# Scale and shift applied while the transpose is copied out, gate weights applied to the keys: a hybrid encoder layer on eight cores

## The chip, the cores and the metric

One Trainium2 chip, all eight of its cores. Each core runs the same program on its own quarter of one of the two sequences. The metric is the device time in microseconds of the slowest core. Names of engines: PE is TensorE, ACT is ScalarE, DVE is VectorE, POOL is GpSimd, SP is SyncE, which here only starts transfers.

## The reference

One layer of a bidirectional encoder: an RMS norm with a scale and a shift per column, one projection that feeds windowed attention and a two-direction mLSTM, an output projection, and a feed-forward network. What the change touches is the first line and the chunk states of the mLSTM:

```python
hmix = rms_norm(x, g_norm1) * (1.0 + scale1) + shift1
proj = hmix @ w_in
q_a, k_a, v_a, q_m, k_m, v_m, o_m, gates = jnp.split(proj, IN_SPLITS, axis=-1)
...
w = jnp.exp(a - a_max[..., None])
kv_c = jnp.einsum('bchs,bchsk,bchsv->bchkv', w, kc, vc)
n_c = jnp.einsum('bchs,bchsk->bchk', w, kc)
...
c_new = decay[..., None, None] * c_st + inj[..., None, None] * kv
n_new = decay[..., None] * n_st + inj[..., None] * nn
```

The sequence has 8192 rows of 1024 columns, the mLSTM 4 heads of 128 and chunks of 128 rows.

## The kernel before

The program has four stages with a fence between them: the modulation vectors and the cast of the input weights; the passes; the output projection, under which the weights of the feed-forward network are loaded and cast; and the feed-forward network.

A core makes five passes, each over 18 tiles of 128 rows (16 of its quarter or of another quarter, and a tile on either side). The first three passes ("slot") only carry the mLSTM state through other quarters; the fourth ("F") is the forward direction with attention, the fifth ("B") the backward direction. A pass has four kinds of work, written as generators and interleaved: T makes a normed tile and transposes it, A projects a pair of tiles, B is the mLSTM of a pair (two chunks), C the attention.

T (`make_hmix_tile`, `gen_T`): ACT squares the tile and sums (L594), DVE and POOL make the reciprocal root (L580, L582), DVE multiplies by it and by the broadcast scale (L598), POOL adds the broadcast shift and rounds to bf16 (L600), POOL multiplies the two outer tiles by a flag (L603), PE transposes eight blocks into one PSUM bank (L608), and ACT copies them out in one instruction (L946, or L951 for an outer tile). Scale and shift lie along the free axis there, so each takes a whole 128x1024 tile. B (`gen_B`): PE transposes the keys of a chunk (L843) and ACT copies them out (L845); POOL multiplies the values by the gate weight of each row (L848); PE makes keys times values (L907); POOL decays the state (L910), DVE adds (L912).

A small planner (`Prog`) sets the order. It goes through the operations with a cost for each, starts the one that could start first by these costs, and looks at most WINDOW unstarted operations ahead on each engine. The order on each engine is fixed by it before the program runs. A buffer is one unit for it, so an instruction that writes a buffer waits on a semaphore for the one before that wrote any part of it, on its own engine too (but not on PE):

```python
            if d.isdma or dma or d.eng != eng:
                keep.append(d)
            elif eng in self.SAME_RAW:
                keep.append(d)
```

## Time and profile before

| | us |
|---|---|
| median of 3 runs | 2245.46 |
| fastest run | 2241.97 |
| profiled execution, its own time | 2254.95 |
| span of its slowest core, the one shown | 2253.4 |
| spans of the eight cores | 2224.2 to 2253.4 |

The span is the time from the first to the last instruction of one core. In the profiled execution the modulation stage ends at about 168 us, the passes at 1413 us, the output projection at 1741 us. The passes' borders (388, 558, 733 and 1161 us) are read from the few instructions that hand the state of one pass to the next (L1012 and L1007). Around such a border the two passes overlap, and the first tiles of a pass are made before it.

### The profile page before, as it was taken

The numbers are of one execution on the slowest core, as the hardware profiler recorded it, in microseconds if no ns is written. First come the engines' busy times: TensorE is split into PE (matmuls) and PEld (weight loads), VectorE is DVE, ScalarE is ACT, GpSimd is POOL, SyncE is SP. The second block draws the span as 40 slices with busy tenths as digits, with TensorE's granted clock in tenths as the row PEclk, the third lists the DMA queues.
The fourth block names the chain that finished last, engine by engine and source line by source line (L and its number), as shares of the span: only waits on it lengthen the run. The fifth ranks groups of instructions, "written<-read, shape, count | busy, mean of one in ns | idle before, by whom it ended". The sixth has DMA issues, their size and how long they took to land.

```text
span 2253.4 us, 38016 instructions; the slowest of 8 cores (2224.2 to 2253.4 us)
## 1 busy us (share of the span) xinstructions
PE 1525.0 (68%) x11072; PEld 1013.3 (45%) x11072; DVE 1014.6 (45%) x1904; ACT 953.9 (42%) x2004; POOL 823.6 (37%) x706
## 2 busy tenths in 40 slices
PE   4743666656666777776767776243443999999998
PEld 1312434434434555555544554011111777766665
DVE  0013565655556666665657765322442222222222
ACT  0004675666656566665666664122111222222211
POOL 0006566565566455565663543011241011111100
PEclk9876797787788899899879777566676999999999
DMA  8982111111111111110211100798873001111100
GB/s 248 319 253 76 57 57 57 57 57 57 57 57 56 56 58 43 43 43 34 72 34 41 53 24 20 217 284 247 260 232 106 20 19 39 38 38 39 38 20 20
DMA packets 79098, 199.66 MB, mean 89 GB/s; under 512 B 9392, under 2 KB 13488, under 8 KB 78768
## 3 DMA queue, kind: packets, MB, share of 16 engines
q1 hardware_dynamic: 78896, 197.24, 28.1%
q8 instruction: 94, 1.54, 0.3%
q14 instruction: 108, 0.88, 0.1%
HBM read 163.66 MB, written 33.55 MB: 88 GB/s over the span
## 4 chain that ended last, share of the span: by engine, by line
PE 46%; DMA 12%; issue 11%; ACT 11%; DVE 10%; POOL 6%; SPq 3%; DVEq 0%; ACTq 0%; POOLq 0%
PE psum L1213 14%; PE psum L629 8%; PE psum L620 7%; PE psum L1229 7%; DMA arena<-w_fi 3%; DMA arena<-w_main 3%; DMA arena<-w_fo 3%; SPq L386 2%; PE psum L1140 2%; DMA arena<-w_mod 2%; ACT arena L946 2%; DVE arena L651 2%; PE psum L608 1%; POOL arena L600 1%; POOL arena L695 1%
## 5 line engine op out<-in xcount | busy, mean ns | idle before, releaser
L620 PE MATMUL psum<-arena 128*128 128x258 bf16 (+1 forms) x2048 | 320.4, 302 | 78.4 <-ACT arena L689 12.9
L1213 PE MATMUL psum<-arena 128*128 128x256 bf16 x2816 | 316.6, 277 | 21.4 <-ACT arena L1204 21.4
L582 POOL TENSOR_TENSOR arena<-arena 128x1 f32<-128x1 f32 (+1 forms) x154 | 104.0, 677 | 573.7 <-DVE arena L580 537.6
L629 PE MATMUL psum<-arena 128*128 128x512 bf16 (+1 forms) x912 | 251.4, 428 | 82.5 <-ACT arena L831 35.1
L1213 PEld LDWEIGHTS psum<-arena 128*128 128x128 bf16 x2816 | 279.0, 99 | 58.3 <-issue 22.6
L620 PEld LDWEIGHTS psum<-arena 128*128 128x128 bf16 x2048 | 206.8, 108 | 143.8 <-issue 103.1
L600 POOL TENSOR_TENSOR arena<-arena 128x1024 bf16<-128x1024 f32 x90 | 213.1, 2368 | 116.0 <-DVE arena L598 85.1
L651 DVE SCALAR_TENSOR_TENSOR arena<-arena 128x256 bf16<-128x256 f32 x224 | 188.1, 841 | 116.6 <-ACT arena L649 98.7
L629 PEld LDWEIGHTS psum<-arena 128*128 128x128 bf16 x912 | 90.7, 112 | 193.7 <-issue 151.0
L1219 DVE TENSOR_TENSOR arena<-psum,arena 128x256 bf16<-128x256 f32 x176 | 74.7, 425 | 220.1 <-PE psum L1213 154.0
L1218 ACT ACTIVATE arena<-psum 128x256 f32<-128x256 f32 x176 | 67.5, 384 | 233.2 <-PE psum L1213 224.9
L639 ACT ACTIVATE arena<-psum,arena 128x256 f32<-128x256 f32 x224 | 125.5, 562 | 86.8 <-PE psum L620 35.4
L1229 PE MATMUL psum<-arena 128*128 128x512 bf16 x704 | 153.2, 379 | 7.3 <-DVE arena L1219 7.3
L642 DVE SCALAR_TENSOR_TENSOR arena<-psum,arena 128x256 f32<-128x256 f32 x224 | 107.2, 479 | 112.3 <-ACT arena L639 50.4
L598 DVE SCALAR_TENSOR_TENSOR arena<-arena 128x1024 f32<-128x1024 f32 x90 | 136.0, 1511 | 28.1 <-POOL arena L582 16.9
L444 ACT CAST arena<-arena 128x704 bf16<-128x704 f32 (+1 forms) x37 | 31.9, 863 | 235.6 <-DMA arena<-w_main 139.9
L495 PE MATMUL psum<-arena 128*128 128x512 f32 x192 | 95.5, 658 | 52.2 <-DMA arena<-w_mod 49.9
L695 POOL TENSOR_TENSOR arena<-arena 128x1024 bf16<-128x1024 f32 x48 | 114.8, 2391 | 37.5 <-DVE arena L580 12.2
L446 POOL CAST arena<-arena 128x704 bf16<-128x704 f32 (+1 forms) x22 | 20.9, 948 | 278.7 <-DMA arena<-w_main 155.8
L649 ACT ACTIVATE arena<-arena 128x256 f32<-128x256 f32 x224 | 92.4, 416 | 65.7 <-DVE arena L645 39.6
L608 PE MATMUL psum<-arena 128*128 128x128 bf16 x720 | 68.7, 248 | 73.9 <-POOL arena L603 43.2
L645 DVE SCALAR_TENSOR_TENSOR arena<-psum,arena 128x256 f32<-128x256 f32 x224 | 107.9, 482 | 19.2 <-DVE arena L642 0.9
(136 smaller groups left out, 2466.3 us busy)
## 6 DMA issues: line engine op xcount, KB each, us to landing
arena<-xp SPq DMA_DIRECT2D x106, 512.0 KB, 4.1
arena<-w_mod SPq DMA_DIRECT2D x12, 2048.0 KB, 19.1
arena<-w_fi SPq DMA_DIRECT2D x64, 352.0 KB, 6.5
arena<-w_main SPq DMA_DIRECT2D x16, 736.0 KB, 13.3
arena<-w_fo SPq DMA_DIRECT2D x44, 256.0 KB, 5.5
x_s<-arena SPq DMA_DIRECT2D x16, 512.0 KB, 5.3
arena<-x_s SPq DMA_DIRECT2D x16, 512.0 KB, 3.9
out<-arena SPq DMA_DIRECT2D x16, 512.0 KB, 2.6
```

Source lines behind the costliest of these rows:

```text
L582: P.op("pool", lambda e: e.tensor_tensor(out=ssq_ap, in0=ssq_ap, in1=mhalf.ap[:, 0:n], op=ALU.pow), reads=[ssq_tile, mhalf], writes=[ssq_t ...
L598: P.op("dve", lambda e: e.scalar_tensor_tensor(out=t1.ap, in0=xt.ap, scalar=st.ap[:, 0:1], in1=Ab.ap, op0=ALU.mult, op1=ALU.mult), reads=[ ...
L600: P.op("pool", lambda e: e.tensor_tensor(out=hm.ap, in0=t1.ap, in1=Bb.ap, op=ALU.add), reads=[t1, Bb], writes=[hm], c=2.4)
L620: P.op("pe", lambda e, kc=kc: e.matmul(pt.ap[:, 0:n], lhsT=Wb.ap[:, kc, col0:col0 + 128], rhs=hp.ap[:, kc, off:off + n], start=(kc == 0), ...
L629: P.op("pe", lambda e, kc=kc: e.matmul(pt.ap[:, 0:ncols], lhsT=lhs_ap[:, kc, :], rhs=wt.ap[:, kc, col0:col0 + ncols], start=(kc == 0), sto ...
L639: P.op("act", lambda e: e.activation(out=cv.ap[:, 0, :], in_=pt.ap[:, 0:256], func=AF.Identity, scale=w0, bias=cb_t.ap[:, chunk:chunk + 1] ...
L642: P.op("dve", lambda e: e.scalar_tensor_tensor(out=cv.ap[:, 1, :], in0=pt.ap[:, 1:257], scalar=w1, in1=cv.ap[:, 0, :], op0=ALU.mult, op1=A ...
L645: P.op("dve", lambda e: e.scalar_tensor_tensor(out=cv.ap[:, 0, :], in0=pt.ap[:, 2:258], scalar=w2, in1=cv.ap[:, 1, :], op0=ALU.mult, op1=A ...
L651: P.op("dve", lambda e: e.scalar_tensor_tensor(out=dst_ap, in0=cv.ap[:, 2, :], scalar=1.0, in1=cv.ap[:, 0, :], op0=ALU.add, op1=ALU.mult), ...
L695: P.op("pool", lambda e, Ex=Ex, PA=PA, kb=kb: e.tensor_tensor(out=PA.ap, in0=Ex.ap, in1=EB.ap[:, kb, :, :], op=ALU.mult), reads=[Ex, EB], ...
L1213: P.op("pe", lambda e, kc=kc, pt=pt, half=half, col=col: e.matmul(pt.ap[:, half * 256:(half + 1) * 256], lhsT=Wfi.ap[:, kc, col:col + 128] ...
L1229: P.op("pe", lambda e, f=f, pt=pt, half=half, t=t: e.matmul(pt.ap, lhsT=gu.ap[:, f, t * 128:(t + 1) * 128], rhs=Wfo.ap[:, f, half * 512:(h ...
```

## The change

The scale and shift vectors are transposed once, by 16 small matmuls into 16 columns (`AB_fm`), so that in the transposed layout they are one value per partition. T then has no DVE and no POOL pass over the tile: ACT multiplies the tile by the reciprocal root (a new instruction, f32 to f32), PE transposes eight f32 blocks into a pair of PSUM banks, and ACT copies each block out by an instruction of its own, with a scale and a bias that are read from `AB_fm`. The outer tiles are multiplied by their flag on DVE after that. In B the gate weight is multiplied into the keys: four ACT instructions per chunk, one for each head, copy them out with a scale, and the POOL product with the values is gone. The decay and the sum of the state become four DVE instructions per chunk. WINDOW goes from 400 to 160.

```diff
-    WINDOW = 400
+    WINDOW = 160
...
+        ptf, pbf = ps1()
+        for j_, src_ in enumerate((A1_b, B1_b)):
+            for kc in range(8):
+                P.op("pe", lambda e, j_=j_, kc=kc, src_=src_: e.matmul(ptf.ap[:, j_ * 8 + kc:j_ * 8 + kc + 1],
+                                                                     lhsT=src_.ap[0:1, kc * 128:(kc + 1) * 128],
+                                                                     rhs=ones_f.ap[0:1, 0:1], start=True, stop=True),
+                     reads=[src_, ones_f], writes=pbf)
+        P.op("dve", lambda e: e.tensor_copy(out=AB_fm.ap.rearrange("p a b -> p (a b)"), in_=ptf.ap[:, 0:16]),
+             reads=pbf, writes=[AB_fm])
...
-            hm = hm_ring[i % 2]
+            hm = hm_ring[0]
...
-            t1 = t1_ring[0]
-            P.op("dve", lambda e: e.scalar_tensor_tensor(out=t1.ap, in0=xt.ap, scalar=st.ap[:, 0:1], in1=Ab.ap,
-                                                         op0=ALU.mult, op1=ALU.mult), reads=[xt, st, Ab], writes=[t1], c=1.3)
-            P.op("pool", lambda e: e.tensor_tensor(out=hm.ap, in0=t1.ap, in1=Bb.ap, op=ALU.add),
-                 reads=[t1, Bb], writes=[hm], c=2.4)
...
-            pt, pb = ps1()
-            pv = pt.ap.bitcast(BF16).rearrange("p (a b) -> p a b", a=8)
+            t1 = t1_ring[i % 2]
+            P.op("act", lambda e: e.activation(out=t1.ap, in_=xt.ap, func=AF.Identity, scale=st.ap[:, 0:1]),
+                 reads=[xt, st], writes=[t1], c=1.05)
+            pt, pb = ps2()
+            pv = pt.ap.rearrange("p (a b) -> p a b", a=8)
             for kc in range(8):
-                P.op("pe", lambda e, kc=kc: e.transpose(out=pv[:, kc, :], in_=hm.ap[:, kc * 128:(kc + 1) * 128],
-                                                        identity=ident_b), reads=[hm, cm_b], writes=pb)
+                P.op("pe", lambda e, kc=kc: e.transpose(out=pv[:, kc, :], in_=t1.ap[:, kc * 128:(kc + 1) * 128],
+                                                        identity=ident_f), reads=[t1, cm_f], writes=pb, c=0.1)
             return pv, pb, pt
+
+        def evac_hmix(pv, pb, dst_fn, dst_tile):
+            for kc in range(8):
+                P.op("act", lambda e, kc=kc: e.activation(out=dst_fn(kc), in_=pv[:, kc, :], func=AF.Identity,
+                                                          scale=AB_fm.ap[:, 0, kc:kc + 1], bias=AB_fm.ap[:, 1, kc:kc + 1]),
+                     reads=pb + [AB_fm], writes=[dst_tile], c=0.2)
...
-                    P.op("act", lambda e, ci=ci, pv=pv: e.copy(out=ktok.ap[:, ci, :], in_=pv.rearrange("p a b -> p (a b)")),
-                         reads=pb, writes=[ktok])
+                    for h in range(4):
+                        P.op("act", lambda e, ci=ci, h=h, pv=pv: e.activation(out=ktok.ap[:, ci, h * 128:(h + 1) * 128], in_=pv[:, h, :],
+                                                                            func=AF.Identity, scale=wq[:, ci, h:h + 1]),
+                             reads=pb + [gt], writes=[ktok], c=0.2)
                     pfree(pt)
-                    P.op("pool", lambda e, ci=ci: e.tensor_tensor(out=wv.ap[:, ci, :, :], in0=vaug.ap[:, ci, :, :],
-                                                                in1=bc(wq[:, ci, :].unsqueeze(2), [128, 4, 129]), op=ALU.mult),
-                         reads=[vaug, gt], writes=[wv])
...
-                                                                       rhs=wv.ap[:, ci, h, :], start=True, stop=True),
-                             reads=[ktok, wv], writes=pbk)
-                    P.op("pool", lambda e, ci=ci: e.tensor_tensor(out=Cst.ap, in0=Cst.ap, in1=bc(dcy[:, ci, :].unsqueeze(2), [128, 4, 129]),
-                                                                 op=ALU.mult), reads=[Cst, gt], writes=[Cst], c=1.0)
-                    P.op("dve", lambda e, kv=kv: e.tensor_tensor(out=Cst.ap, in0=kv[:, :, 0:129], in1=Cst.ap, op=ALU.add),
-                         reads=pbk + [Cst], writes=[Cst])
+                                                                       rhs=vaug.ap[:, ci, h, :], start=True, stop=True),
+                             reads=[ktok, vaug], writes=pbk)
+                    for h in range(4):
+                        P.op("dve", lambda e, ci=ci, h=h, kv=kv: e.scalar_tensor_tensor(out=Cst.ap[:, h, :], in0=Cst.ap[:, h, :],
+                                                                                      scalar=dcy[:, ci, h:h + 1], in1=kv[:, h, 0:129],
+                                                                                      op0=ALU.mult, op1=ALU.add),
+                             reads=pbk + [Cst, gt], writes=[Cst], c=0.25)
...
-                    P.op("act", lambda e, dstt=dstt, half=half, pv=pv: e.copy(out=dstt.ap[:, :, 1 + half * 128:1 + (half + 1) * 128], in_=pv),
-                         reads=pb, writes=[dstt])
+                    evac_hmix(pv, pb, lambda kc, dstt=dstt, half=half: dstt.ap[:, kc, 1 + half * 128:1 + (half + 1) * 128], dstt)
```

What ACT is to do in about one pair of the first slot pass, in order, before (L946 is the copy of a transposed tile, L845 that of a chunk's keys, L639 and L649 belong to the convolution, L807 and L809 to the gates):

```order
L946 COPY arena<-psum 128x8x128
L594 ACTIVATE arena<-arena 128x1024
L639 ACTIVATE arena<-psum,arena 128x256
L649 ACTIVATE arena<-arena 128x256
L946 COPY arena<-psum 128x8x128
L807 ACTIVATE arena<-arena 128x8
L809 ACTIVATE arena<-arena 128x8
L639 ACTIVATE arena<-psum,arena 128x256
L757 CAST arena<-psum 128x4x128 x2
L845 COPY arena<-psum 128x512
```

And after the change, at the same place, with the line numbers of the changed kernel (L606 is the square, L610 the new product, L621 the copies of a tile, L859 those of a chunk's keys, L652 and L662 the convolution, L822 and L841 to L844 the gates):

```order
L621 ACTIVATE arena<-psum,arena 128x128 x8
L652 ACTIVATE arena<-psum,arena 128x256
L606 ACTIVATE arena<-arena 128x1024
L841 ACTIVATE arena<-arena 128x8
L842 ACTIVATE arena<-psum,arena 128x8
L844 ACTIVATE arena<-psum 128x8
L662 ACTIVATE arena<-arena 128x256
L610 ACTIVATE arena<-arena 128x1024
L859 ACTIVATE arena<-psum,arena 128x128 x4
L652 ACTIVATE arena<-psum,arena 128x256
L621 ACTIVATE arena<-psum,arena 128x128 x5
```

The one copy per tile has become a run of eight, the one per chunk a run of four, and the square has got a second full-tile instruction behind it. Over the whole program 571 of the 720 copies of tiles stand right ahead of another one, and 241 of the 320 copies of keys. On POOL, in the same pass, before (L600 is the shift, L848 the product with the values, L910 the decay):

```order
L600 TENSOR_TENSOR arena<-arena 128x1024
L582 TENSOR_TENSOR arena<-arena 128x1
L848 TENSOR_TENSOR arena<-arena 128x516
L960 COPY arena<-arena 128x8
L848 TENSOR_TENSOR arena<-arena 128x516
L600 TENSOR_TENSOR arena<-arena 128x1024
L582 TENSOR_TENSOR arena<-arena 128x1
L910 TENSOR_TENSOR arena<-arena 128x516
```

And after it (L594 is now the reciprocal root):

```order
L970 COPY arena<-arena 128x8
L974 COPY arena<-arena 128x8
L594 TENSOR_TENSOR arena<-arena 128x1 x2
L840 MEMSET arena 128x8
L970 COPY arena<-arena 128x8
```

Only small instructions are left on POOL in a slot pass. The order of the output projection and of the feed-forward network is the same, row for row, before and after, and with WINDOW alone at 160 the planner gives the order of before on every engine.

## Rows read from the trace of the kernel before

**Rows 1.** The windows view: busy us (x instructions) of each engine, granted clock, DMA.

```profile
...
168.00:388.00 220.00, 126.36 (x937) 80.12 (x937) 111.56 (x211) 127.36 (x237) 138.12 (x123) 0.75 0.20 65
388.00:558.00 170.00, 111.02 (x805) 70.28 (x806) 97.70 (x181) 108.25 (x206) 101.12 (x93) 0.77 0.18 57
558.00:733.00 175.00, 116.97 (x881) 73.80 (x879) 101.02 (x189) 111.89 (x215) 102.32 (x95) 0.81 0.18 55
733.00:1161.00 428.00, 304.87 (x2974) 226.67 (x2972) 273.44 (x524) 270.95 (x573) 249.28 (x182) 0.90 0.15 48
1161.00:1413.00 252.00, 168.78 (x1288) 121.79 (x1288) 168.52 (x336) 149.31 (x333) 109.74 (x99) 0.79 0.10 36
...
1741.00:2253.00 512.00, 476.25 (x3634) 354.76 (x3632) 138.51 (x266) 114.62 (x248) 48.30 (x42) 0.98 0.09 30
...
```

**Rows 2.** The chain of waits by line, 388 to 733 us.

```profile
...
by line: PE psum L629 20.2%; issue 18.7%; PE psum L620 13.1%; ACT arena L946 4.5%; PE psum L608 3.2%; ACT arena L639 3.0%; ACT arena L594 2.9%; DVE arena L651 2.7%; ACT L649 2.6%; ACT arena L649 2.6%; DVE arena L912 2.1%; POOL arena L600 2.
...
```

**Rows 3.** The waits view, 388 to 733 us: total us, times, longest.

```profile
...
PE psum L629 <- ACT arena L831: 27.2, 10, 3.9
...
```

**Rows 4.** Groups by shape, ACT: busy us, mean ns of one, idle before.

```profile
...
L639 ACT ACTIVATE arena<-psum,arena 128x256 f32<-128x256 f32 x224 | 125.5, 562 | 86.8 <-PE psum L620 35.4 <-DVE arena L651 17.8 <-PE psum L608 8.4
...
L594 ACT ACTIVATE arena<-arena 128x1024 bf16<-128x1024 f32 x90 | 95.0, 1056 | 9.9 <-DMA arena<-xp 9.3 <-issue 0.2
...
L946 ACT COPY arena<-psum 128x1024 bf16<-128x1024 bf16 x80 | 81.8, 1023 | 31.8 <-PE psum L608 21.3 <-PE psum L620 5.9 <-PE psum L762 1.9
...
L1218 ACT ACTIVATE arena<-psum 128x256 f32<-128x256 f32 x176 | 67.5, 384 | 233.2 <-PE psum L1213 224.9 <-PE psum L1202 8.2
...
L864 ACT ACTIVATE arena<-psum,arena 128x128 f32<-128x128 f32 x128 | 46.7, 365 | 21.1 <-PE psum L860 11.1 <-PE psum L907 2.6 <-PE psum L843 0.5
L845 ACT COPY arena<-psum 128x512 bf16<-128x512 bf16 x80 | 46.5, 581 | 6.5 <-PE psum L843 5.9
...
L829 ACT ACTIVATE arena<-psum,arena 128x8 f32<-128x8 f32 x40 | 10.7, 268 | 3.7
...
L662 ACT CAST arena<-psum 128x128 bf16<-128x128 f32 x36 | 9.5, 264 | 19.5 <-PE psum L659 11.8 <-PE psum L629 7.6
...
L831 ACT ACTIVATE arena<-psum 128x8 f32<-128x8 f32 x40 | 7.1, 178 | 3.6
...
```

**Rows 5.** ACT in order of time: start, us, engine, line.

```profile
...
1196.73 0.62 ACT L916 CAST arena<-arena 128x516 bf16<-128x516 f32 x1
1197.26 1.74 ACT L864 ACTIVATE arena<-psum,arena 128x128 f32<-128x128 f32 x4
1198.90 0.56 ACT L639 ACTIVATE arena<-psum,arena 128x256 f32<-128x256 f32 x1
...
```

**Rows 6.** Windows of L594 alone; each tile counts twice, pass and accumulator read.

```profile
...
168.00:388.00 220.00, 29.83 (x52) 0.75 0.20 65
388.00:558.00 170.00, 20.62 (x36) 0.77 0.18 57
...
733.00:1161.00 428.00, 21.89 (x38) 0.90 0.15 48
...
```

**Rows 7.** Groups by shape, POOL and DVE, same columns as Rows 4.

```profile
...
L600 POOL TENSOR_TENSOR arena<-arena 128x1024 bf16<-128x1024 f32 x90 | 213.1, 2368 | 116.0 <-DVE arena L598 85.1 <-DVE arena L710 17.2 <-DVE arena L580 5.3
...
L651 DVE SCALAR_TENSOR_TENSOR arena<-arena 128x256 bf16<-128x256 f32 x224 | 188.1, 841 | 116.6 <-ACT arena L649 98.7 <-ACT arena L918 7.7 <-ACT arena L757 4.8
...
L598 DVE SCALAR_TENSOR_TENSOR arena<-arena 128x1024 f32<-128x1024 f32 x90 | 136.0, 1511 | 28.1 <-POOL arena L582 16.9 <-POOL arena L600 6.7 <-POOL arena L827 4.1
...
L848 POOL TENSOR_TENSOR arena<-arena 128x516 bf16<-128x516 bf16 x80 | 93.4, 1168 | 15.6 <-ACT arena L831 6.2 <-PE psum L629 5.3 <-ACT arena L649 0.3
...
```

**Rows 8.** Groups by shape, PE, same columns as Rows 4.

```profile
...
L495 PE MATMUL psum<-arena 128*128 128x512 f32 x192 | 95.5, 658 | 52.2 <-DMA arena<-w_mod 49.9 <-DVE arena L505 2.4
...
L608 PE MATMUL psum<-arena 128*128 128x128 bf16 x720 | 68.7, 248 | 73.9 <-POOL arena L603 43.2 <-POOL arena L600 25.6 <-POOL arena L827 4.3
...
L860 PE MATMUL psum<-arena 128*128 128x128 f32 x256 | 45.2, 329 | 4.5 <-POOL arena L836 3.6 <-ACT arena L689 0.4 <-ACT arena L649 0.4
...
```

22 lines of the change are left out of this document (12 added, 10 removed).

## The prediction

> **What bounds the kernel now.** I read the windows view first, cut at the stages and at the borders of the passes [rows 1]. In the feed-forward network PE is busy for 476 of 512 us, 93%: there one engine is the bound. In the passes none is. In the slot pass from 388 to 558 us ACT is busy for 108 of 170 us, PE for 111, POOL for 101 and DVE for 98; in the F pass, 733 to 1161 us, PE has 71%, ACT and DVE 63 and 64%, POOL 58%. The granted clock of PE is 0.77 to 0.81 in the slot passes, so PE runs part of the time at the lower of its two levels, 1.2 and 2.4 GHz. Next I read the chain of waits of the slot passes [rows 2]: it goes mostly through PE's projections (L629, L620) and through issue, and the largest ACT entry is the copy of the transposed tile, L946, with 4.5%; POOL's L600 has 2.1%. So a slot pass lasts as long as it does because four engines that are each some 60% busy hand small pieces to each other in a fixed order. What ends it is a loop, not a queue. The waits view has a sample of such a loop: PE's L629 stands for 27.2 us in 345 us because ACT has not yet done the last gate instruction, L831 [rows 3]. The question for the change is therefore which engine gets more work, and whether its free share is large enough to take it.
>
> **The change, part by part.** It takes work off POOL and DVE and puts more than that on ACT.
>
> What one ACT instruction costs. With 8 columns and a bias read from memory it takes 268 ns (L829), with constants 178 (L831): 90 ns for an operand that is read. L639 reads scale and bias and takes 562 ns for 256 columns, L1218 reads neither and takes 384: 178 ns for two, again about 90 each [rows 4]. A plain copy of 128 columns out of PSUM to bf16 takes 264 ns (L662). So one block copy with scale and bias is worked out as 264 + 2 x 90 = 444 ns, one copy of a head's keys with a scale as 354, and the full-tile product as the square's 1056 + 90 = 1146 ns.
>
> What lies between two instructions. The four L864 write one buffer, each waits for the last one, and four of them take 1.74 us at 365 ns each: (1.74 - 0.365) / 3 = 0.458, so 0.093 us is lost behind each. Instructions that do not depend on each other overlap by 0.09 us: L916 begins at 1196.73 us and lasts 0.62, and the next begins at 1197.26 [rows 4, 5]. The block copies of one tile all write one buffer, so the first case holds within a run, the second at its end. From the changed order, 571 of 720 block copies stand ahead of another: 571 x 0.537 + 149 x 0.354 = 359 us for 90 tiles, 3.99 us each, where L946 takes 1.023 - 0.09 = 0.93 now. With the product (1.146 - 0.09 = 1.06) a tile costs ACT 4.12 us more. The keys: 241 x 0.447 + 79 x 0.264 = 129 us for 80 chunks, 1.61 each, where L845 takes 0.49: 1.12 us more per chunk, 17.9 us per pass of 16 chunks.
>
> The Trainium skill, "ScalarE: Activation LUTs", section "What ACT_TABLE_LOAD costs", puts an operand that is read at about 93 ns and the overlap of instructions back to back at about 93 ns as well; the rows say 90 and 90. The same page's section "Step-by-step: what each stage is for" calls scale and bias a free affine step; by that, as if the operands cost no time, a tile would cost ACT 2.6 us more and not 4.1, and the row of L829 against L831 speaks against it.
>
> The sum by pass. The square L594 shows how many tiles fall into each window: 26, 18 and 19 in the windows shown, 18 in the third and 9 in the last of the 90 [rows 6]. ACT's own time becomes, per window [rows 1]: 127.4 + 26 x 4.12 + 17.9 = 252 of 220 us; 108.3 + 18 x 4.12 + 17.9 = 200 of 170; 111.9 + 92.1 = 204 of 175; for F 271.0 + 96.2 = 367 of 428; for B 149.3 + 55.0 = 204 of 252. In the three slot passes ACT alone needs 656 us where the whole lasts 565 now. There it becomes the bound, whatever is saved elsewhere, and the slot passes are longer by at least 656 - 565 = 91 us. How much of the time a bounding engine is busy has one row in this trace, PE's 93% in the feed-forward network; I take that: 656 / 0.93 = 705, +140 us. With 85%, since the passes have more loops than the feed-forward network, it is 772, +207. In F, ACT would be busy for 86% of the present time and in B for 81%. I take 85% for F, 432 us, +4, and leave B as it is. At 80 and 75% they would be 459 (+31) and 272 (+20). With a gain from POOL and DVE they could be 5% shorter, -34 us together.
>
> What is taken away. POOL loses L600 (213 us) and L848 (93 us), and L603 and L910 beside them, DVE loses L598 (136 us) [rows 7]. In the slot passes none of this shortens the time, since ACT ends last there; it only gives slack to engines that then wait for ACT. DVE gets four small instructions per chunk for the state. Their price is bounded by nothing and by a whole L651 each, 64 x 0.84 = 54 us in a pass, and 18 x 1.51 = 27 us of L598 are gone: DVE's 98 us stay below 125 in any case, far below ACT's 200. ACT covers it; without that cover it would be +27 us a pass at most.
>
> PE. A bf16 transpose costs 68.7 / 720 = 0.095 us, an f32 product of the same shape 45.2 / 128 = 0.353 (two records for each of 128 instructions) [rows 8]. Between nothing and 8 x 0.258 = 2.1 us per tile are added, 37 us to a slot pass. I take the upper end, as the only f32 row of this shape: 111 + 37 = 148 us in a pass that lasts 215, so it lies beside ACT.
>
> The 16 small matmuls stand between PE's modulation products, where PE waits 49.9 us for w_mod [rows 8]; they are hidden by these loads, and without that cover they would cost 16 x 0.35 = 6 us at the most, by the f32 row. WINDOW moves nothing.
>
> New waits. The copies of keys now wait for the gate weight; the order puts them behind the gate instructions on the same engine, so ACT finds it done, and I count nothing; PE's bank for the transposed keys is held that much longer. The x tiles are given back by ACT's product and no longer by L598, so SP's next load waits for ACT; a tile's turn comes every 200 / 18 = 11 us, L594 waits only 9.3 us in all for x now [rows 4], and I count nothing here either.
>
> The other three stages have the same order as before and are counted at zero.
>
> The sum: +140 + 4 + 0 = +144 us on the profiled execution's 2254.95 us (its span is 2253.4, some 1.5 us lie around it), 2399 us. That execution was 0.4% above the median of 2245.46, and on the median the sum gives 2390. Ends: 91 - 34 = +57, or 2302; 207 + 31 + 20 = +258, or 2503.
>
> **The rivals.** About 2% is what a measurement of this kernel can tell from no change, so 2200 to 2290 us is "the same".
>
> The first rival is that PE becomes a second bound. The transposes move from one PSUM bank to a pair and are held until eight slow copies are done, ACT's gate instructions come later, and PE, which takes its work in order, stands at L629 as it does already [rows 3]. PE with less to do in a row gets a lower clock: 148 us at 0.77 are 190 us at 0.6, against ACT's 200. Then both engines wait for each other in turn. With 80% for ACT in the slot passes and 75% in F and B: 656 / 0.8 = 820 (+255), 367 / 0.75 = 490 (+62), and +20: 2583 us. For it speak the clock, which is below 0.82 already, and the sum on PE; against it that ACT's inputs are made well ahead once it is late.
>
> The second is that operands cost no time on ACT. Then a tile costs 2.6 us more and a chunk 0.76, ACT's slot passes 347.6 + 62 x 2.6 + 48 x 0.76 = 545 us, and at 93% they last 586, +21: 2266 us, the same. L829 and L639 speak against it. It is what the free affine step of the Trainium skill's page on ScalarE, named above, would come to.
>
> The third ends on the other side: F and B pay for the slot passes. POOL loses there 28 x 2.37 + 32 x 1.17 = 104 us [rows 7], and DVE may be held up by POOL now: L651 takes 841 ns in the mean for 256 columns, longer than any other row here for as many. If all 104 us were on the path of F and B, they would be shorter by as much, and with slot passes that ACT fills to the last, +91, the sum is -13: 2232 us, the same. Slot passes without the gaps between block copies would make it faster by 2%. It decides from where F and B are held by POOL for more than a seventh of their 680 us. The chain of the slot passes gives POOL's L600 only 2.1% [rows 2], so I see little of that path.
>
> The Trainium skill, "SBUF — State Buffer", section "Who interferes with whom", has DVE and POOL share one pair of ports under an exclusive lock; by it, the less POOL does, the shorter L651 would get, which the mean of 841 ns agrees with, and it is the strongest argument for this third case.
>
> **How the numbers follow.** The forecast, ACT as the bound of the slot passes, has 0.74, and its middle is 2390 us. PE as a second bound has 0.13, operands at no time 0.04, and F and B paying for all 0.09, of which 0.03 are faster by over 2%. So: faster 0.03; the same 0.10, by the rest of the third and the second; slower 0.87. The range begins at 2290, a little below the forecast's lower end of 2302, where "the same" begins, and goes to 2520, a little above its upper end of 2503; it leaves out 0.13 for the same and the faster cases, and some half of the first rival.
>
> **What would show it.** In the profile after, block copies have a mean near 444 ns, the product near 1146, the copies of keys near 354, and and with the squares they make some 630 us on ACT. In the slot passes ACT is busy for nine tenths, the chain goes through ACT, and POOL falls below a third of its present time. The three slot passes last 660 to 770 us, F and B about 680 together, as now; L651's mean falls. The rest of the program shows the same times. The prediction is wrong if ACT's busy share in the slot passes stays below 80% while they get longer (then it is the first rival), if the block copies take less than 350 ns, or if F and B differ from now by more than 50 us.

## The result, and the profile after

The changed kernel takes 2559.88 us (median of ten runs) against 2246.13, a ratio of 1.139 with an interval from 1.137 to 1.141. The time is 314 us longer, where 144 were forecast, and it lies outside the range. The direction was right, the size was not. In some executions of every kernel here the cores of one die show a lower granted clock and take some per cent longer; the ratios, and the medians of the experiments below, leave these out, and for this pair that makes 2557.12 against 2244.37 us, 313 us more.

The windows view after, with the columns of [rows 1]; the borders of the passes are read from the same instructions as before:

```profile
...
168.00:470.00 302.00, 148.40 (x894) 100.11 (x904) 76.92 (x234) 228.22 (x477) 28.16 (x63) 0.66 0.14 47
470.00:704.00 234.00, 130.59 (x809) 85.22 (x816) 71.47 (x216) 186.94 (x398) 13.90 (x42) 0.70 0.13 41
704.00:941.00 237.00, 136.61 (x863) 91.26 (x870) 72.46 (x217) 190.29 (x408) 14.30 (x43) 0.73 0.13 42
941.00:1432.00 491.00, 344.45 (x2996) 259.64 (x3010) 243.74 (x564) 347.79 (x775) 161.42 (x130) 0.80 0.13 44
1432.00:1730.00 298.00, 185.10 (x1266) 132.71 (x1280) 151.30 (x373) 201.01 (x466) 43.16 (x56) 0.75 0.08 27
...
2043.00:2555.00 512.00, 474.48 (x3616) 354.99 (x3632) 137.93 (x266) 114.59 (x248) 48.24 (x42) 0.98 0.08 30
...
```

The three slot passes last 302, 234 and 237 us, 773 together, where they lasted 565 [rows 1]; F lasts 491 instead of 428 and B 298 instead of 252. The five passes together are 317 us longer. The feed-forward network has its 512 us. The output projection takes 313 us where it took 328; the core that is shown before was late there (from the last instruction of the passes to the first of the feed-forward network it took 312 us, on six of the other seven 290 to 301, and after the change 291 to 300 on all eight), so I do not count these 15 us to the change; with them the two spans differ by 302 us. POOL has fallen from 101 to 14 us in the second slot pass and DVE from 98 to 71; ACT has risen from 108 to 187, and PE's granted clock has fallen from 0.77 to 0.70. ACT is busy for 76% of the first slot pass and 80% of the other two, for 71% of F and for 67% of B. POOL and DVE got less to do, and that did not make up for what ACT got: the loss is in all five passes, in B too, where ACT still has a third of the time free. One thing that could have grown on ACT did not: it loads a table for its functions 81 times before and 81 times after, at 1.28 us each.

The groups by shape after, with busy us, the mean of one in ns, and the idle time before:

```profile
...
L621 ACT ACTIVATE arena<-psum,arena 128x128 bf16<-128x128 f32 x720 | 330.4, 459 | 100.5 <-PE psum L615 25.3 <-PE psum L919 17.8 <-POOL arena L974 1.9
...
L615 PE MATMUL psum<-arena 128*128 128x128 f32 x720 | 134.7, 349 | 133.0 <-ACT arena L610 77.8 <-ACT arena L820 25.2 <-DVE arena L655 13.3
...
L664 DVE SCALAR_TENSOR_TENSOR arena<-arena 128x256 bf16<-128x256 f32 x224 | 118.9, 531 | 277.0 <-ACT arena L662 268.7 <-ACT arena L820 6.7
L859 ACT ACTIVATE arena<-psum,arena 128x128 bf16<-128x128 bf16 x320 | 116.8, 365 | 24.2 <-ACT arena L859 0.8 <-ACT arena L844 0.2
...
L923 DVE SCALAR_TENSOR_TENSOR arena<-arena,psum 128x129 f32<-128x129 f32 x320 | 110.9, 346 | 88.2 <-PE psum L919 69.6 <-DVE arena L923 0.5
...
L610 ACT ACTIVATE arena<-arena 128x1024 f32<-128x1024 f32 x90 | 102.8, 1143 | 16.3 <-POOL arena L594 16.2
...
```

The prices came out as worked out from [rows 4]: a block copy 459 ns (444 forecast), the product 1143 (1146), a copy of keys 365 (354). The f32 transpose takes 134.7 / 720 = 0.187 us on PE, not the 0.353 of an f32 product [rows 8]. L664, which was L651, has fallen from 841 ns to 531 [rows 7]. L923 is the step of the state, four per chunk at 346 ns. The chain of waits, first of the second and third slot pass, then of F:

```profile
...
by line: ACT arena L621 25.5%; issue 21.0%; PE psum L642 11.2%; PE psum L615 8.2%; ACT arena L859 6.4%; PE psum L633 5.2%; ACT arena L610 2.8%; ACT arena L652 2.4%; ACT arena L606 2.1%; PE psum L919 1.9%; ACT arena L662 1.8%; ACTq L219 1.4%
...
```

```profile
...
by line: PE psum L633 17.9%; issue 16.5%; ACT arena L621 10.6%; PE psum L642 10.1%; ACT arena L702 3.9%; ACT arena L859 3.5%; ACT arena L652 2.9%; POOL arena L708 2.4%; PE psum L696 2.1%; DVE arena L658 1.9%; PE psum L672 1.9%; DVE arena L6
...
```

In the slot passes the six largest ACT entries make 41%; before, the ACT entries in the part of the line that is printed made 15.6%, and the largest entries were PE's [rows 2]. In F it is still PE, but ACT's block copies have 10.6%.

What ACT does between two gate instructions of a slot pass, in order of time, and then PE at the same place:

```profile
...
561.76 0.21 ACT L822 ACTIVATE arena<-arena 128x8 f32<-128x8 f32 x1
561.88 0.55 ACT L652 ACTIVATE arena<-psum,arena 128x256 f32<-128x256 f32 x1
563.04 0.56 ACT L652 ACTIVATE arena<-psum,arena 128x256 f32<-128x256 f32 x1 [0.61 <-PE psum L856]
563.50 3.77 ACT L621 ACTIVATE arena<-psum,arena 128x128 bf16<-128x128 f32 x7
567.17 0.20 ACT L841 ACTIVATE arena<-arena 128x8 f32<-128x8 f32 x1
...
567.82 0.18 ACT L844 ACTIVATE arena<-psum 128x8 f32<-128x8 f32 x1
...
```

```profile
...
562.78 0.38 PE L856 MATMUL psum<-arena 128*128 128x128 bf16 x4
568.14 1.88 PE L633 MATMUL psum<-arena 128*128 128x258 bf16 x8 [4.98 <-ACT arena L844]
...
```

L822 ends at 561.97 us. The gate instruction that follows it in the mathematics, L841, stands behind two convolution steps and seven block copies, and begins at 567.17. PE, which needs the last gate instruction's PSUM bank, stands still for 4.98 us. It can do nothing else there, since it works in order too. The planner counts the seven copies at 0.2 us each; they take 3.77 together. The waits view of the second and third slot pass has this as PE's largest wait:

```profile
...
PE psum L633 <- ACT arena L844: 52.1, 11, 5.1
...
```

ACT's own waits for others in the 471 us of these two passes, the two largest:

```profile
...
ACT arena L770 <- PE psum L775: 18.5, 18, 2.5
ACT arena L621 <- PE psum L615: 11.6, 6, 4.2
...
```

All of ACT's waits in that stretch come to some 58 us, so with the gaps inside its runs ACT is taken for 413 of 471 us, 88%. It is the engine that the second and third slot pass wait for most, as forecast, though it fills them less than the 93% that I had taken.

### The profile page after: what moved, and what is told of

Its sections match the earlier page's. It is cut to its first block, busy times and chain, and to the rows that moved or that the text cites. A ratio compares the mean times of both kernels' runs of the same rounds, so it can differ in the third digit from the quotient of the medians.

```text
span 2555.6 us, 41054 instructions; the slowest of 8 cores (2541.1 to 2555.6 us)
## 1 busy us (share of the span) xinstructions
PE 1639.4 (64%) x11025; PEld 1112.9 (44%) x11104; DVE 876.7 (34%) x2065; ACT 1340.4 (52%) x2964; POOL 384.1 (15%) x446
## 4 chain that ended last, share of the span: by engine, by line
PE 42%; ACT 24%; issue 13%; DMA 8%; DVE 6%; SPq 4%; POOL 2%; ACTq 1%; DVEq 0%; POOLq 0%
PE psum L1227 12%; ACT arena L621 11%; PE psum L642 6%; PE psum L633 6%; PE psum L1243 6%; SPq L386 3%; PE psum L615 3%; ACT arena L859 3%; DMA arena<-w_fi 3%; PE psum L1154 2%; ACT arena L652 2%; DMA arena<-w_fo 2%; DMA arena<-w_mod 1%; DMA arena<-w_main 1%; ACT arena L610 1%
## 5 line engine op out<-in xcount | busy, mean ns | idle before, releaser
L633 PE MATMUL psum<-arena 128*128 128x258 bf16 (+1 forms) x2048 | 377.6, 339 | 201.2 <-ACT arena L844 83.3
L621 ACT ACTIVATE arena<-psum,arena 128x128 bf16<-128x128 f32 x720 | 330.4, 459 | 100.5 <-PE psum L615 25.3
L633 PEld LDWEIGHTS psum<-arena 128*128 128x128 bf16 x2048 | 229.5, 119 | 293.2 <-issue 231.6
L1227 PEld LDWEIGHTS psum<-arena 128*128 128x128 bf16 x2816 | 279.2, 99 | 58.5 <-issue 22.6
L642 PE MATMUL psum<-arena 128*128 128x512 bf16 (+1 forms) x856 | 220.1, 407 | 69.5 <-ACT arena L621 33.4
L615 PE MATMUL psum<-arena 128*128 128x128 f32 x720 | 134.7, 349 | 133.0 <-ACT arena L610 77.8
L664 DVE SCALAR_TENSOR_TENSOR arena<-arena 128x256 bf16<-128x256 f32 x224 | 118.9, 531 | 277.0 <-ACT arena L662 268.7
L594 POOL TENSOR_TENSOR arena<-arena 128x1 f32<-128x1 f32 (+1 forms) x154 | 94.5, 616 | 756.3 <-DVE arena L592 694.9
L615 PEld LDWEIGHTS psum<-arena 128*128 128x128 f32 x720 | 112.8, 184 | 147.6 <-issue 146.4
L642 PEld LDWEIGHTS psum<-arena 128*128 128x128 bf16 x912 | 90.4, 111 | 165.4 <-issue 117.9
L652 ACT ACTIVATE arena<-psum,arena 128x256 f32<-128x256 f32 x224 | 124.0, 559 | 40.8 <-PE psum L633 26.7
L923 DVE SCALAR_TENSOR_TENSOR arena<-arena,psum 128x129 f32<-128x129 f32 x320 | 110.9, 346 | 88.2 <-PE psum L919 69.6
L859 ACT ACTIVATE arena<-psum,arena 128x128 bf16<-128x128 bf16 x320 | 116.8, 365 | 24.2 <-ACT arena L859 0.8
L708 POOL TENSOR_TENSOR arena<-arena 128x1024 bf16<-128x1024 f32 x48 | 113.2, 2358 | 90.1 <-ACT arena L702 33.4
```

Source lines behind the costliest of these rows:

```text
L615: P.op("pe", lambda e, kc=kc: e.transpose(out=pv[:, kc, :], in_=t1.ap[:, kc * 128:(kc + 1) * 128], identity=ident_f), reads=[t1, cm_f], wr ...
L621: P.op("act", lambda e, kc=kc: e.activation(out=dst_fn(kc), in_=pv[:, kc, :], func=AF.Identity, scale=AB_fm.ap[:, 0, kc:kc + 1], bias=AB_f ...
L633: P.op("pe", lambda e, kc=kc: e.matmul(pt.ap[:, 0:n], lhsT=Wb.ap[:, kc, col0:col0 + 128], rhs=hp.ap[:, kc, off:off + n], start=(kc == 0), ...
L642: P.op("pe", lambda e, kc=kc: e.matmul(pt.ap[:, 0:ncols], lhsT=lhs_ap[:, kc, :], rhs=wt.ap[:, kc, col0:col0 + ncols], start=(kc == 0), sto ...
L652: P.op("act", lambda e: e.activation(out=cv.ap[:, 0, :], in_=pt.ap[:, 0:256], func=AF.Identity, scale=w0, bias=cb_t.ap[:, chunk:chunk + 1] ...
L664: P.op("dve", lambda e: e.scalar_tensor_tensor(out=dst_ap, in0=cv.ap[:, 2, :], scalar=1.0, in1=cv.ap[:, 0, :], op0=ALU.add, op1=ALU.mult), ...
```

## The experiments

Theory A: ACT's place in its fixed order is what the passes pay for. Theory B: PE is, by f32 transposes, pairs of banks and a lower clock. Theory C: the order is, by the planner's too small costs. All times are medians, and each ratio is against runs of the kernel before on the same chip.

**The two halves.** The first run has the tile part of the change and the keys and state of before, the second the keys and state part and the tiles of before:

```diff
 e1:  keys copied by one ACT instruction, POOL weighs the values and decays the state, as before
 e2:  four scaled copies of keys, four state steps on DVE; make_hmix_tile as before, WINDOW = 400 as before
```

> The tile part of the change alone; keys, values and state as before (POOL weighs the values and decays the state). Theory A, ACT's fixed queue sets the pace of the passes: the tiles are 371 of the 461 us by which ACT's own time was worked out to grow, so four fifths of the added 314 us stay, 2490 us, give or take 30. Theory B, PE's f32 transposes, the pairs of banks and the lower clock set it: all of them are in this part, so the whole 314 us stay, 2540 to 2570. Theory C, the planner's too small costs set it: like A, 2450 to 2500.

> The keys and state part alone; the tiles as before, WINDOW at 160. Theory A: ACT gets 90 us more in all, the passes have ACT at 62%, so a part shows: 2260 to 2310 us. Theory B: PE's work is as before and POOL has less, 2200 to 2250. Theory C: the keys' copies are planned at 0.2 us and take 0.45, 2260 to 2300.

Measured: 2452.15 us, ratio 1.092 [1.090, 1.094], +209; and 2292.70, ratio 1.022 [1.020, 1.024], +49. The second run was built with WINDOW at 400, not at 160 as its expectation says. The first is a little below A's span, well below B's and inside C's; the second is inside A's and C's and above B's. Each half alone makes the kernel slower, so there is no half to keep as it is. Together they add 258; another 54 us come only when both are in.

**The planner's costs.**

```diff
-                                                        identity=ident_f), reads=[t1, cm_f], writes=pb, c=0.1)
+                                                        identity=ident_f), reads=[t1, cm_f], writes=pb, c=0.19)
...
-                     reads=pb + [AB_fm], writes=[dst_tile], c=0.2)
+                     reads=pb + [AB_fm], writes=[dst_tile], c=0.54)
...
-                             reads=pb + [gt], writes=[ktok], c=0.2)
+                             reads=pb + [gt], writes=[ktok], c=0.45)
```

> The changed kernel; only the planner's costs are set to what the trace shows: 0.54 us for a block copy of a tile, 0.45 for one of the keys, 0.19 for an f32 transpose. Theory A: ACT has the same work, so within 2% of 2560. Theory C: the order was the fault, so at least a third of the 314 us comes back, 2350 to 2450. Theory B: no change, 2540 to 2580.

Measured: 2558.30 us, ratio 1.140 [1.138, 1.142]. Theory C falls: with these three costs near the measured ones the planner makes another order on every engine, and it takes as long. In that order PE's L633 waits 39.6 us for L844 in the whole program, where it waited 83.3, and nothing is gained by it.

**No waits inside a run.** The copies of one tile write different columns, so the semaphore between them is not needed; the last one still releases the readers.

```diff
-            elif eng in self.SAME_RAW:
+            elif eng in self.SAME_RAW and not (after is not None and d is after[0]):
                 keep.append(d)
```

> The changed kernel; a block copy no longer waits for the one before it of the same tile or chunk (they write different columns; readers still wait for the last). By the trace of before, 0.093 us lost becomes 0.09 us of overlap 812 times, 148 us of ACT's time. Theory A: 100 to 150 us less, 2410 to 2460. Theory B: within 1% of 2560. Theory C: some 50 us less.

Measured: 2397.57 us, ratio 1.069 [1.067, 1.071], 160 us less than the changed kernel, a little more than the 148 us of ACT's time and a little more than A's span. About half of the loss goes with semaphores between copies that have nothing to say to each other. Three of its windows, the second slot pass, F and B:

```profile
...
427.00:632.00 205.00, 129.74 (x817) 84.44 (x816) 71.36 (x215) 168.60 (x398) 13.94 (x42) 0.73 0.14 47
...
837.00:1292.00 455.00, 328.95 (x3017) 245.14 (x3015) 244.23 (x566) 330.64 (x776) 160.85 (x130) 0.86 0.14 47
1292.00:1569.00 277.00, 182.03 (x1280) 128.55 (x1280) 150.50 (x371) 188.52 (x467) 43.55 (x56) 0.76 0.09 30
...
```

The slot pass has gone from 234 to 205 us, F from 491 to 455 and B from 298 to 277, with the same instructions in the same order on every engine. Only ACT's time is less. PE's clock has risen with it, in F from 0.80 to 0.86.

**PE's transposes in bf16.**

```diff
-            pt, pb = ps2()
-            pv = pt.ap.rearrange("p (a b) -> p a b", a=8)
+            pt, pb = ps1()
+            pv = pt.ap.bitcast(BF16).rearrange("p (a b) -> p a b", a=8)
...
-        t1_ring = [A.tile([128, D], F32, "t1_%d" % i) for i in range(2)]
+        t1_ring = [A.tile([128, D], BF16, "t1_%d" % i) for i in range(2)]
```

> The changed kernel; the product of tile and reciprocal root is stored in bf16 and transposed in bf16 into one PSUM bank instead of a pair. By the trace after, an f32 transpose takes 134.7 / 720 = 0.187 us, a bf16 one took 0.095: 66 us less for PE. Theory A, ACT's queue: ACT has the same instructions, so within 2% of 2560 us, 2510 to 2580. Theory B, PE, banks and clock: at least a third of the 314 us comes back, 2350 to 2455.

Measured: 2491.43 us, ratio 1.114 [1.103, 1.124]. The transposes themselves are as cheap as thought:

```profile
...
L615 PE MATMUL psum<-arena 128*128 128x128 bf16 x720 | 77.6, 271 | 124.0 <-ACT arena L610 75.0 <-ACT arena L621 21.6 <-ACT arena L859 18.6
...
```

Some 66 us come back, with an interval of 24 us to either side; that lies between the two expectations, nearer to A's, and misses both. So the f32 transposes and the pair of banks account for about a fifth of the loss, less than the third that theory B asks for.

**One copy per tile.**

```diff
-            for kc in range(8):
-                P.op("act", lambda e, kc=kc: e.activation(out=dst_fn(kc), in_=pv[:, kc, :], func=AF.Identity,
-                                                          scale=AB_fm.ap[:, 0, kc:kc + 1], bias=AB_fm.ap[:, 1, kc:kc + 1]),
+            P.op("act", lambda e: e.copy(out=dst_fn(slice(0, 8)), in_=pv), reads=pb + [AB_fm], writes=[dst_tile])
```

> The changed kernel, but each transposed tile is copied out by one ACT instruction from the pair of banks, without scale and shift: the modulation of the first norm is left out. It shows the price of the eight copies. By rows a tile costs ACT some 3.1 us less, 279 us in all. Theory A: most of that comes off, 2300 to 2370. Theory B: transposes and banks are as in the changed kernel, so above 2480.

Measured: 2298.72 us, ratio 1.024 [1.022, 1.026], at the lower end of A's span. Some 258 us go with the eight copies, though f32 transposes and pairs of banks stay. What is left is of the size of the keys part.

**A version built from theory A, and one step further.** Keys and state as before, bf16 transposes, four copies on ACT and four on DVE out of two banks, no waits between copies of a tile; then the product on DVE as well:

```diff
 e7:
+            for kc in range(4, 8):
+                P.op("dve", lambda e, kc=kc: e.tensor_scalar(out=dst_fn(kc), in0=pv[:, kc + 4, :], scalar1=AB_fm.ap[:, 0, kc:kc + 1],
+                                                             scalar2=AB_fm.ap[:, 1, kc:kc + 1], op0=ALU.mult, op1=ALU.add),
+                     reads=[pb[1], AB_fm], writes=[dst_tile], c=0.3, group=grp)
 e8, besides:
-            P.op("act", lambda e: e.activation(out=t1.ap, in_=xt.ap, func=AF.Identity, scale=st.ap[:, 0:1]),
+            P.op("dve", lambda e: e.tensor_scalar(out=t1.ap, in0=xt.ap, scalar1=st.ap[:, 0:1], scalar2=None, op0=ALU.mult),
```

> A version from theory A: keys and state as before the change, bf16 transposes, four block copies on ACT from one bank and four on DVE from the other, none waiting for another of the same tile. A tile costs ACT 1.06 + 4 x 0.36 - 0.93 = 1.6 us more than before the change, 141 us in all; DVE some 0.3 less, POOL loses L600. The tiles-only version gained 209 us for 371 of ACT, so some 0.56 per us: theory A 2246 + 80 = 2325, less what POOL's relief gives, 2270 to 2330. Theory B: PE as before the change, 2200 to 2260.

> As the last one, but the product of tile and reciprocal root is on DVE and not on ACT. ACT gets 4 x 0.36 - 0.93 = 0.5 us per tile more than before the change, 46 us in all, DVE some 0.35 (0.7 and 4 x 0.29 for 1.51), 32 us; POOL loses 213 us and a tile's chain 2.4. Theory A: near or under the kernel before, 2190 to 2270. Theory B: 2200 to 2260, so this one tells them apart only against the last one.

Measured: 2208.75 us, ratio 0.984 [0.982, 0.987], and 2172.61, ratio 0.969 [0.966, 0.971]. Both are faster than the kernel before, the first by 1.6%, which the prediction would call the same. Both are faster than theory A's spans, by 61 and 17 us at their near ends, and the first lies in theory B's, so these two runs do not speak for A. It had given too little to something that these versions save; the relief of POOL and the shorter chain of a tile are likely, but were not tried one by one. The windows of the second, pass by pass, and its new instructions:

```profile
...
168.00:363.00 195.00, 117.15 (x915) 79.31 (x925) 116.16 (x310) 139.78 (x314) 64.78 (x95) 0.76 0.23 74
363.00:518.00 155.00, 104.11 (x805) 69.57 (x811) 96.70 (x259) 116.64 (x259) 50.77 (x73) 0.82 0.19 62
518.00:671.00 153.00, 107.25 (x853) 72.57 (x863) 99.62 (x257) 117.73 (x263) 52.71 (x75) 0.81 0.19 61
671.00:1098.00 427.00, 307.73 (x2977) 232.33 (x2992) 280.40 (x611) 277.97 (x632) 198.36 (x162) 0.89 0.15 51
1098.00:1346.00 248.00, 165.45 (x1279) 120.90 (x1291) 165.52 (x376) 157.36 (x368) 80.47 (x88) 0.81 0.10 33
...
```

```profile
...
L634 ACT ACTIVATE arena<-psum,arena 128x128 bf16<-128x128 bf16 x360 | 142.7, 460 | 32.3 <-PE psum L627 30.8 <-POOL arena L987 0.8 <-PE psum L650 0.6
...
L638 DVE TENSOR_SCALAR arena<-psum,arena 128x128 bf16<-128x128 bf16 x360 | 101.6, 339 | 21.5 <-PE psum L627 8.9 <-PE psum L650 5.2 <-PE psum L792 4.4
...
L622 DVE TENSOR_SCALAR arena<-arena 128x1024 bf16<-128x1024 f32 x90 | 80.9, 902 | 15.1 <-POOL arena L606 14.7
...
```

Three slot passes take 503 us instead of 565, F and B 675 instead of 680 [rows 1]. In the second slot pass ACT has 117 us where it had 108, POOL 51 where it had 101, and DVE 97 where it had 98.

**The gate bank.** DVE copies the gate columns out of PSUM, so that their bank no longer waits for ACT's L844.

```diff
+                P.op("dve", lambda e: e.tensor_copy(out=gcp.ap, in_=ptc.ap[:, 0:16]), reads=pbc, writes=[gcp])
```

> The changed kernel, but DVE copies the 16 gate columns out of PSUM at once, and ACT's last two gate instructions read the copy: their PSUM bank no longer has to wait for ACT. In the trace after, PE's L633 waits 83.3 us for ACT's L844, and that bank is the only thing it could want of it. If ACT's own time is the whole bound (theory A in its narrow form), 2530 to 2575 us. If PE, held by a bank that ACT gives back late, feeds ACT too late in turn (the loop form of theory A), 40 to 100 us less, 2460 to 2520. Theory B, PE's own work, no change.

Measured: 2549.96 us, ratio 1.133 with a wide interval, 1.122 to 1.145: no change that can be seen. That is what A in its narrow form said, and B; the loop form of A, which asked for 40 to 100 us less, is not borne out here. PE's largest wait in the second and third slot pass is now at another place:

```profile
...
PE psum L616 <- ACT arena L844: 41.3, 11, 4.8
...
```

In this kernel's numbering L616 is the transpose of a tile and L844 the exponential of the gate weights, which was L841. The wait of L633 was a symptom; with the bank free, PE stops elsewhere, again at ACT.

**Plain copies, eight per tile.**

```diff
-                P.op("act", lambda e, kc=kc: e.activation(out=dst_fn(kc), in_=pv[:, kc, :], func=AF.Identity,
-                                                          scale=AB_fm.ap[:, 0, kc:kc + 1], bias=AB_fm.ap[:, 1, kc:kc + 1]),
+                P.op("act", lambda e, kc=kc: e.copy(out=dst_fn(kc), in_=pv[:, kc, :]),
```

> The changed kernel; a tile is still copied out by eight ACT instructions, each waiting for the last, but they are plain copies: the scale and shift of the first norm are left out. It prices the two operands that are read. By rows an instruction is 0.18 us shorter, 130 us in all. Theory A: 2410 to 2460 us. If operands cost nothing, within 1% of 2560; that is the rival with 0.04. Theory B: above 2520.

Measured: 2417.19 us, ratio 1.074 [1.059, 1.089]. So some 140 us come off with the two operands, as the price of 90 ns each would have it:

```profile
...
L621 ACT CAST arena<-psum 128x128 bf16<-128x128 f32 x720 | 192.7, 268 | 92.0 <-PE psum L918 18.2 <-PE psum L615 16.0 <-POOL arena L973 3.7
...
```

268 ns against 459. The second rival of the prediction falls. This run and the one without waits inside a run are the cleanest of all, since the sequence of instructions on every engine is that of the changed kernel. Its F and B:

```profile
...
846.00:1306.00 460.00, 325.10 (x3014) 242.82 (x3012) 243.75 (x565) 320.54 (x775) 162.08 (x131) 0.87 0.14 47
1306.00:1582.00 276.00, 178.55 (x1280) 127.07 (x1280) 149.73 (x371) 184.53 (x466) 42.47 (x55) 0.78 0.09 30
...
```

Of the copies, 144 stand in F and 88 in B. ACT's time in them falls by 27.5 and 16.8 us, and F is 31 us shorter and B 22, though ACT was busy for only 71 and 67% there. In the three slot passes it falls by 93 us, and they are 95 us shorter.

**The split version with the keys part.**

```diff
+                    grp = object()
                     for h in range(4):
                         P.op("act", lambda e, ci=ci, h=h, pv=pv: e.activation(out=ktok.ap[:, ci, h * 128:(h + 1) * 128], in_=pv[:, h, :],
```

> The version with the product on DVE and the copies split, with the keys and state part of the change added, its four copies not waiting for each other: ACT gets 4 x 0.27 - 0.49 = 0.6 us per chunk more, 47 us in all, POOL loses 184 us. Theory A: slower than the split version alone by 20 to 50 us, 2190 to 2225, since POOL is no longer what is waited for. If POOL is still on the path: faster, 2120 to 2165.

Measured: 2245.88 us, ratio 0.998 [0.988, 1.007], 73 us slower than the split version, and more than expected. In the second slot pass ACT has 127 us where the split version had 117, DVE 103 where it had 97, and POOL 15 where it had 51. So POOL does better with the values and the state than ACT and DVE; which of the two costs the 73 us was not tried.

**Idle work on ACT alone.** The kernel before, with eight more ACT instructions per tile whose result nobody reads; in the second run they are tied to the copy of their tile.

```diff
                 pfree(ptt)
+                for kc in range(8):
+                    P.op("act", lambda e: e.activation(out=junk.ap, in_=ident_f, func=AF.Identity, scale=cb_t.ap[:, 0:1],
+                                                       bias=cb_t.ap[:, 1:2]), reads=[cm_f, cb_t], writes=[junk], c=0.2)
 e13, besides:
-                         reads=pb, writes=[dstt])
+                         reads=pb, writes=[dstt, mark])
 (and mark among the reads of the eight)
```

> The kernel before, with nothing of the change. After the copy of each tile ACT gets a run of eight more instructions, 128 columns each with a scale and a bias that are read, that write an unused buffer which nobody waits for and each wait for the last, planned at 0.2 us as in the changed kernel: about 4.3 us per tile, 387 us in all, where the change gave a tile 4.1 us more. PE, DVE, POOL, the banks and every wait of the other engines stay as they are. Theory A, that ACT's place in its fixed queue is what the passes pay for, in F and B too where ACT has 37 and 41% free: F 40 to 70 us longer than 429, B 25 to 45 longer than 253, the slot passes 110 to 200 longer than 564 together, 2430 to 2550 in all. If F and B have room for it, as the forecast had it: F within 15 us, B within 10. Theory B, PE and its banks: the slot passes too grow by less than 100.

> As the last one, but each run of eight idle instructions is tied to its tile: it stands behind the copy of its tile and ahead of the copy of the next, as the real copies do, so B gets its nine or ten runs too, and F its own. In the last one the planner had pulled runs ahead of their tiles: F got 195 of them and lasted 50 us more, B got none and lasted the same. If ACT's place in the queue is the cause in F and B: B longer by 20 to 45 us (40 to 48 us of runs), F by 40 to 70, 2440 to 2520 in all. If runs that stand behind their tile cost less than real copies, since nobody waits for them: B within 10 us, and the real change's growth there comes from the wait for the copies and not from ACT's time.

Measured, the first: 2429.34 us, ratio 1.082 [1.079, 1.085]. Where the idle work fell in F and in B, with ACT's busy us:

```profile
...
869.00:1348.00 479.00, 95.91 (x195) 0.86 0.13 43
1348.00:1601.00 253.00, 0.00 (x0) 0.79 0.10 35
...
```

F got 96 us of it and lasted 479 us, 51 more than its 428; B got none and lasted 253, against 252. The slot passes got the other 258 and grew by 136. So B stayed out of theory A's span here, but it had no idle work to show. The second: ratio 1.111 [1.098, 1.123], 2472.30 us in its fastest execution. Its windows on core 5, and beside them F and B of core 5 before:

```profile
...
168.00:439.00 271.00, 133.99 (x938) 85.19 (x939) 108.55 (x209) 216.60 (x429) 134.35 (x119) 0.70 0.15 49
439.00:646.00 207.00, 123.96 (x816) 75.98 (x814) 89.28 (x183) 174.80 (x349) 102.41 (x94) 0.70 0.14 47
646.00:852.00 206.00, 126.77 (x861) 79.04 (x862) 90.68 (x187) 177.32 (x358) 102.07 (x95) 0.74 0.14 47
852.00:1341.00 489.00, 332.89 (x2979) 243.49 (x2977) 264.53 (x531) 337.04 (x728) 249.99 (x182) 0.83 0.12 43
1341.00:1646.00 305.00, 185.22 (x1293) 129.19 (x1291) 177.35 (x335) 191.42 (x423) 106.18 (x100) 0.73 0.08 29
...
```

```profile
...
740.00:1170.00 430.00, 302.89 (x2974) 225.30 (x2971) 275.73 (x523) 271.53 (x573) 249.25 (x182) 0.90 0.14 48
1170.00:1428.00 258.00, 173.37 (x1288) 124.67 (x1288) 169.67 (x339) 149.86 (x334) 109.64 (x99) 0.78 0.10 35
...
```

```profile
...
852.00:1341.00 489.00, 74.72 (x152) 0.83 0.12 43
1341.00:1646.00 305.00, 43.27 (x88) 0.73 0.08 29
...
```

With 75 us of idle ACT work F is 59 us longer, with 43 us B is 47 longer, and the slot passes take 684 us. Nothing of the change is in this kernel; the work of PE, DVE and POOL and the banks are those of before. Their order is not: the planner, with more operations to place, put the other instructions into another sequence on every engine, in all passes but B of the first run. So by these two runs alone the other order could be a part of it; in the run with the planner's costs another order changed nothing that can be measured. Per microsecond of idle ACT work the price was 0.5 us in F of the first run, 0.8 in F of the second and 1.1 in B; what says the same at an unchanged order are the runs without waits and with plain copies.

## Why the prediction was wrong

**What held.** ACT as the engine that gets the work and that the slot passes wait for; the prices of its instructions, the 0.09 us between dependent ones and the 90 ns per operand that is read; the other stages at zero, but for the 15 us of one core. The rise is what is left after the relief of DVE and POOL, so that relief did not save the change; how much it gave was not measured. WINDOW was never run by itself, so that it moves nothing rests on the planner's order alone. PE's term was taken too high: 0.187 us for an f32 transpose and not 0.353. The two operands of a block copy cost 459 - 268 = 191 ns, and eight copies in a row took 2.90 us without the waits where seven had taken 3.77 with them; the Trainium skill's 93 ns per operand in "ScalarE: Activation LUTs", section "What ACT_TABLE_LOAD costs", agrees with the first. L651 fell from 841 to 531 ns as POOL emptied, and stayed at 840 in the first run with idle ACT work, where POOL had all its work; that is as the lock in "SBUF — State Buffer", section "Who interferes with whom", of the Trainium skill has it. Before, it had 2.7% of the chain of the slot passes [rows 2], and what its fall was worth is not shown.

**The step that failed** is "I take 85% for F, 432 us, +4, and leave B as it is". It treats an engine's free share as room: ACT was busy for 63 and 59% there, so up to some 85% the added work was to cost nothing. The measured terms are +63 and +46 us. The plain copies show what stands in its place: with every engine's order kept, 27.5 us less of ACT's time in F and 16.8 in B made them 31 and 22 us shorter, so ACT's time was on the path of both while a third of it was free. ACT's added time was 77 us in F and 52 in B [rows 1] and came out at 0.8 and 0.9 us per us, beside 0.5 to 1.1 for the idle work. The picture that I make of it is not shown link by link: in a pass that is bound by no engine the work goes round from PE to ACT to DVE to ACT, each in a fixed order, and what ACT spends on something else makes the next link late. The idle time before that was ACT waiting for links that the delay then moved along with it.

**The second term, mis-sized,** is the 93% that ACT was to fill in the slot passes. I took it from the feed-forward network, where PE has long runs of independent products. The 656 us of ACT are 85% of the 773 us that the three passes took, at the far end that I had worked out; this term is +208 us and not +140, the largest single miss. Busy without the gaps, ACT filled 78% of the three passes. That is below the 80% that the prediction named as the sign of its first rival, so the sign came up, and it was badly chosen, since the runs speak against that rival. With hindsight the sum with 85%, and F and B at the price of ACT's added time, is 207 + 77 + 52 = 336 us; the passes show 208 + 63 + 46 = 317.

**The rivals.** The first had nearly the right time, 2583 us, and 490 us for F where 491 were measured, by the wrong way: bf16 transposes and one bank, which take away most of what it was built on, bring back some 66 of 313 us. PE's clock did fall as it said, from 0.77 to 0.70, but with idle ACT work it is 0.72 and 0.70 there too, without more work on PE, and without waits between copies it rises again, with PE's instructions and their order kept: the clock follows ACT's delay. The second falls with the plain copies. The third, that F and B get shorter by POOL's relief, has its sign wrong for this kernel. The split version, which relieves POOL and adds little to ACT, is 3% faster than the kernel before, but 62 us of that are in the slot passes and 5 in F and B, where the third rival had put it; the prediction had no place for that.

**What stays open.** The 54 us that the two halves add only together were not taken apart. Nor was it tried how much of the split version's gain is POOL's relief and how much the missing POOL step in a tile's chain. The price of a microsecond of ACT holds a part that goes through PE's clock: with idle work PE was busy for 333 us of F instead of 303, with the same instructions at 0.83 instead of 0.90. How much of F's 59 us that makes was not separated. And the price is no constant: the first split version has 27 us more of ACT's time in F than the kernel before (298 against 271), with less on POOL and DVE, and F is 4 us shorter (424 against 428).

## What to carry to other kernels

Where no engine is the bound, idle time on an engine is not room: if the chain of waits goes through it, count added work there at half to all of its time, as it came out here, and check with idle work on that engine before building the change, with the order of the other instructions held fixed. Folding a pass over a tile into a copy cost more than the pass here, where one copy became eight, each with operands to read and a wait for the last, on one engine; split over two engines and without the waits it was faster than before. Before moving work, look for the engine that the move relieves and the one that it loads, and spread the new pieces over two engines, without semaphores between pieces that write different columns.

## What was unexpected of the hardware

An f32 transpose of 128x128 took 0.187 us on PE where an f32 product of the same shape took 0.353 [rows 8], and a bf16 transpose 0.095 before and 0.108 in the run with bf16 transposes. Waits between ACT instructions on the same engine cost more than the gap that they show: taking away 812 of them brought 160 us, 0.2 us each, of which some 0.09 are the gap and the rest the overlap that it prevents. DVE's product of a 128x1024 f32 tile with one value per row took 902 ns with bf16 out, where the form with a second tile and f32 out, L598, had taken 1511 [rows 7].
